# A scan, a key product and two logarithms change places between the output pass of one recurrence head and the start of the next

**Profiler page.** How to read it: one execution, slowest core, us unless ns; L and a number is a source line. 1 busy time by engine, 2 the same in 40 slices (tenths; PEclk the granted TensorE clock), 3 DMA queues, 4 the chain that set the end, 5 groups by cost and what they waited for, 6 DMA issues and landing times.

```text
span 1246.7 us, 17615 instructions; the slowest of 8 cores (1236.7 to 1246.7 us)
## 1 busy us (share of the span) xinstructions
PE 1164.6 (93%) x7032; PEld 579.4 (46%) x7032; DVE 773.2 (62%) x1205; ACT 531.0 (43%) x931; POOL 176.4 (14%) x193
## 2 busy tenths in 40 slices
PE   5889989888877989999999999999999999999997
PEld 3444447454544544444444444544444444444443
DVE  6876577767675144444444469975474655653688
ACT  3466697676775465222222247722303021123332
POOL 1000000311113012444444320000000000000000
PEclk9899989979998989999999999999999999999998
DMA  8823520111015258333333166080422322220122
GB/s 174 232 95 100 136 55 2 18 18 21 15 18 101 69 76 185 73 73 72 73 72 72 68 165 156 1 124 13 68 34 42 57 39 34 34 34 1 52 102 118
DMA packets 43509, 90.10 MB, mean 72 GB/s; under 512 B 2722, under 2 KB 25634, under 8 KB 41764
## 3 DMA queue, kind: packets, MB, share of 16 engines
q0 software_dynamic: 30768, 39.85, 21.4%
q1 hardware_dynamic: 12660, 49.14, 11.4%
HBM read 115.71 MB, written 13.11 MB: 103 GB/s over the span
## 4 chain that ended last, share of the span: by engine, by line
PE 78%; ACT 9%; DVE 6%; DMA 4%; issue 2%; SPq 0%; POOL 0%; DVEq 0%; ACTq 0%; POOLq 0%
PE pp L1141 18%; PE pp L1152 17%; PE pp L1102 13%; PE pp L1107 7%; PE pp L898 6%; ACT big L1162 5%; PE pp L798 3%; PE pp L1124 3%; PE pp L895 2%; DVE big L1497 2%; PE pp L794 2%; PE pp L852 1%; DMA big<-w_nv 1%; PE pp L791 1%; DMA big<-mem 1%
## 5 line engine op out<-in xcount | busy, mean ns | idle before, releaser
L1162 ACT ACTIVATE big<-pp 128x512 f32<-128x512 f32 (+6 forms) x476 | 316.5, 686 | 602.2 <-PE pp L1141 264.9
L1497 DVE TENSOR_TENSOR big<-pp,big 128x512 f32<-128x512 f32 (+2 forms) x480 | 319.4, 672 | 318.1 <-ACT big L1162 131.9
L1141 PE MATMUL pp<-big 128*128 128x512 bf16 x1024 | 224.0, 379 | 0.3 <-ACT big L1162 0.3
L1152 PE MATMUL pp<-big 128*128 128x512 bf16 x1024 | 222.5, 379 | 0.0
L1102 PE MATMUL pp<-big 128*128 128x512 bf16 x768 | 181.4, 379 | 1.2 <-ACT big L1162 1.2
L1152 PEld LDWEIGHTS pp<-big 128*128 128x128 bf16 x1024 | 100.1, 98 | 120.9
L1141 PEld LDWEIGHTS pp<-big 128*128 128x128 bf16 x1024 | 99.7, 98 | 118.4 <-ACT big L1162 0.5
L1102 PEld LDWEIGHTS pp<-big 128*128 128x128 bf16 x768 | 75.1, 98 | 91.7 <-issue 1.3
L898 PE MATMUL pp<-big 128*128 128x512 bf16 x448 | 108.0, 390 | 3.9 <-ACT big L1162 3.9
L1107 PE MATMUL pp<-big 128*128 128x512 bf16 x384 | 98.6, 379 | 0.0
L1162 ACT ACTIVATE big<-big 128x8 f32<-128x8 f32 (+4 forms) x76 | 74.5, 1022 | 19.5 <-DVE big L1778 17.4
(11 more groups left out here) (125 smaller groups left out, 1123.3 us busy)
## 6 DMA issues: line engine op xcount, KB each, us to landing
big<-x SPq DMA_DIRECT2D x32, 512.0 KB, 6.6
big<-w_ff POOLq DMA_DIRECT2D x16, 1024.0 KB, 9.7
y<-big SPq DMA_DIRECT2D x25, 512.0 KB, 2.7
big<-nab SPq DMA_DIRECT2D x8, 1232.0 KB, 6.0
big<-w_mg POOLq DMA_DIRECT2D x8, 768.0 KB, 8.9
big<-y SPq DMA_DIRECT2D x9, 512.0 KB, 15.5
big<-w_hgs POOLq DMA_DIRECT2D x16, 256.0 KB, 4.1
big<-lnp SPq DMA_DIRECT2D x6, 512.0 KB, 8.0
```

The costliest lines, as they stand in the source:

```text
L1141: pe.go(e.matmul(out=bk, lhsT=w1[g % 2][:, kc, fb * 128:(fb + 1) * 128], rhs=x1T[:, kc, tb * 512:(tb + 1) * 512], start=(kc == 0), stop=(k ...
L1152: pe.go(e.matmul(out=bk, lhsT=hT[g_ % 3][:, fb, i * 128:(i + 1) * 128], rhs=w2[g_ % 3][:, fb, hf * 512:(hf + 1) * 512], start=(g_ == g and ...
L1162: act.go(e.activation(out=out, in_=in_, func=func, scale=scale), s)
L1497: dve.go(e.tensor_tensor(out=out, in0=in0, in1=in1, op=op), s)
```

**Timings so far.**

| | us |
|---|---|
| median of 3 runs | 1249.45 |
| lowest run | 1248.65 |
| the profiled execution, its own time | 1247.71 |
| the profiled execution, span of its slowest core | 1246.7 |
| spans of its eight cores | 1236.7 to 1246.7 |
| matrix engine (PE) busy in the span | 1164.6 (93%) |
| VectorE (DVE) busy | 773.2 (62%) |
| ScalarE (ACT) busy | 531.0 (43%) |
| GpSimd (POOL) busy | 176.4 (14%) |

**Task.**

```python
q = silu(hq); v = hi
def gates(fpre, lb):
    f = lb + (1.0 - lb) * sigmoid(fpre)
    k = (1.0 - lb) * sigmoid(-fpre)
    return k, log(f)
# one direction, chunk by chunk of 64 tokens; b = cumsum(g) within the chunk
a = einsum('bhtk,bhtsk,bhsk->bhts', q, exp(b_t - b_s) where s <= t, k)
o = einsum('bhts,bhsv->bhtv', a, v) + einsum('bhtk,bhkv->bhtv', q * exp(b), state)
state = exp(b_last) * state + einsum('bhsk,bhsv->bhkv', k * exp(b_last - b), v)
# both directions added
o = o * rsqrt(mean(square(o)) + RMS_EPS)
o = o * norm_g * silu(hog)
```

**Change tried.** In the output pass of head h (for h = 0, 1, 2) ScalarE takes the logarithms of two halves of the next head's gates before the first squares, as before, and those of the other two between and behind the evictions of the output gate and the second `hg_X`. `hg_X` of half (1,0) leaves the output pass for the start of the next head. On VectorE the scan of half (1,0) stands two steps later, and the scan of half (0,1) and the key product of half (1,0) stand at the start of the next head, the product behind `hg_on`.

```diff


@@ -1367,8 +1367,9 @@
                 if h >= 1:
                     hg_sq(h - 1, 3)
                     hg_rms(h - 1, 3)
+                    hg_X(h, 1, 0)
+                    hg_E(h, 1, 0)
                     hg_X(h, 0, 1)
-                    hg_E(h, 1, 0)
                     hg_E(h, 0, 1)
                 for x in hg_alpha(h):
                     if x[0] == "T" and (h >= 1 or x[1] >= 2):
@@ -1377,19 +1378,20 @@
                         hg_evict(x[1], x[2], x[3])
                 if h < 3:
                     act.wait_ge(v_qt, 4 * h + 4)
-                    for d, j in HALVES:
-                        hg_G_half(h + 1, d, j)
+                    hg_G_half(h + 1, 0, 0)
+                    hg_G_half(h + 1, 1, 1)
                     hg_sq(h, 0)
                     hg_rms(h, 0)
                     hg_X(h + 1, 0, 0)
                     for n in range(4):
                         hg_evict(HGO, h, n)
+                    hg_G_half(h + 1, 1, 0)
                     hg_X(h + 1, 1, 1)
+                    hg_G_half(h + 1, 0, 1)
                     hg_sq(h, 1)
                     hg_rms(h, 1)
                     hg_E(h + 1, 0, 0)
                     hg_E(h + 1, 1, 1)
-                    hg_X(h + 1, 1, 0)
                     hg_sq(h, 2)
                     hg_rms(h, 2)
                     for n in hg_late_v.get(("beta", h), ()):
@@ -1708,7 +1710,9 @@
                     if s < 7:
                         hg_states(h, 2 * s + 1)
                     if h >= 1 and s == 0:
+                        hg_scan(h, 0, 1)
                         hg_on(h - 1, 3)
+                        hg_kt(h, 1, 0)
                         hg_kt(h, 0, 1)
                     if h >= 1 and s in (1, 2):
                         hg_y(h - 1, s + 1)
@@ -1720,21 +1724,17 @@
                     if more and m in (1, 2):
                         hg_scan(h + 1, *HALVES[m - 1])
                     if m == 3:
-                        if more:
-                            hg_scan(h + 1, 1, 0)
                         hg_on(h, 0)
                     if more and m == 4:
                         hg_kt(h + 1, 0, 0)
-                        hg_scan(h + 1, 0, 1)
                     if m == 5:
                         hg_y(h, 0)
                         if more:
+                            hg_scan(h + 1, 1, 0)
                             hg_kt(h + 1, 1, 1)
                         hg_on(h, 1)
                     if m == 6:
                         hg_y(h, 1)
-                    if more and m == 7:
-                        hg_kt(h + 1, 1, 0)
                 hg_on(h, 2)
             hg_y(3, 2)
             hg_on(3, 3)
```

**Forecast.** The prediction took the matrix engine to wait for ScalarE and VectorE around the change. Its terms, 4.3 + 2.4 + 2 - 3 = +5.7 us, gave 1255 us, range 1247 to 1261.

**After the run.** New time over old: 1.0061, so slower.

The changed kernel took 1257.44 us (median of 4 runs, 1256.87 to 1258.23) against 1250.17 us for the kernel before in the same runs: a ratio of 1.0061, with a 95% interval of 1.0041 to 1.0082. The changed kernel is slower by about 7.6 us (0.61% of 1250; by the interval 5.1 to 10.3 us), a change that lies clear of the noise and within 2%.

The account below looks back on a forecast made before the run.

Parts of the forecast that it names:

- the wait that it rested on: Start of a head: third key product behind the normalization awaiting a transpose, ScalarE's last exponential behind it; 4.3 and 2.4 us.
- four terms: Parts of the predicted sum: 4.3 us at head 1, 2.4 at head 2, 2 at head 3, minus 3 in output passes.
- Head 1: Start of head 1: ScalarE's group of exponentials ends at 273.75 instead of 269.44, 4.3 us later, and the matrix engine pays.
- Head 2: Start of head 2: ScalarE's group of exponentials ends at 328.75 instead of 326.35, 2.4 us later, and the matrix engine pays.
- Head 3: Start of head 3: last product slips about 3 us, behind it the memory tokens' load; perhaps 2 us show.
- The output passes: Transitions between heads: earlier evictions and work moved out were allowed a gain of 1 us each, 3 us in all.
- The first evictions: Output pass: first output-gate evictions come about 1.5 us earlier; most of it is handed back at the second squares.
- No table load was added: Output pass: moving two of four logarithms behind the evictions, ahead of the second squares, adds no table load.
- The strongest way to the other side: Transpose moves forward with earlier evictions, a higher clock keeps matrix work short, only gains remain: 1244 us; no separate chance given.

**Why the prediction was right, and where its steps were not.**

The main cause of the measured 7.6 us: one exponential of ScalarE, exp(-b) of half (1,0), one of the four halves of the next head's gates, and the key product of VectorE that needs it were moved from the output pass to the start of the next head, onto the chain through ScalarE for which the matrix engine waits at the start of heads 1 and 2. These two stretches, each from VectorE's first copy of a state to the first mask of the output pass, took 34.30 and 34.33 us instead of 30.11 and 30.31. With the exponential and the product put back into the output pass, and the scan and the logarithms left where the change put them, they took 30.35 us each and the kernel 1250.33 us, 1.0008 of the kernel before. With the logarithms put back instead the kernel took 1259.57 us.

The predicted time was 1255 us, a loss of 5.7 us, and the measured loss was 7.6 us. The direction was right, and so was the wait that it rested on: the product behind a normalization that waits for a transpose, the last exponential behind the product, the matrix engine behind that. What the longer wait does to the clock was missing, and of the four terms only that of head 2's wait came out as it was worked out.

- Head 1, predicted 4.3 us later by that wait. The stretch grew by 4.19 us, but otherwise composed, so the agreement is luck: the start of the value projection moved by 2.56 us (from 7.23 to 9.79 us after the first copy of a state, medians of the cores), and the other 1.63 us are the lower clock behind it. The term was worked out from an execution (core 0) in which the transpose began 4.9 us after the first copy, as the projections ahead of it had run at a low clock, 0.50 from 260 to 265 us; after the change it began 3.2 us after it on all cores. In the execution before the change that was read, the matrix engine did not wait for the query eviction at head 1 at all; the row from which the prediction had that wait was one of head 2. Kernel before, core 0, head 1's value projection, without idle time ahead of it:

```profile
271.70 1.91 PE L883 MATMUL pp<-big 128*128 128x256 bf16 x16
```

- Head 2, predicted 2.4 us: the start of the value projection moved by 2.35 us, as forecast. The stretch grew by 4.02 us. The term left out what the longer idle time does: after 3.81 us of idleness the matrix engine ran at a granted clock of 0.63, where it had had 1.00 after 1.45 us, and that cost another 1.66 us.
- Head 3, predicted 2 us through a later load of the memory tokens. Not seen: that stretch took 34.00 us before and 34.59 after, and its spread over the cores (30.4 to 37.3 us) is far larger. The load was indeed issued 2.7 us later, near the 3 us forecast, but it then took less long. On core 0 it had been issued 4.7 us after the first copy of a state and was waited for for 12.11 us; after the change these were 7.4 and 8.41 us, so it landed 15.8 us behind that mark instead of 16.8. Why it took less long was not tried. The chain of waits of the kernel after, core 0:

```profile
390.12 8.41 DMA big<-mem
```

- The output passes, predicted to gain 1 us each, 3 us in all: this step failed. They changed by -0.75, +0.89 and -0.10 us. The first evictions did come earlier and the matrix engine's wait at the output-gate projections fell from 3.9 to 1.0 us. But, as the prediction itself said, the two logarithms handed behind the evictions stand ahead of ScalarE's squares of the second block of outputs. The second normalization, which needs these squares, was about as late as before, and the matrix engine spent the time gained waiting for its transpose (15.0 us in the three passes instead of 4.8 to 8.2, by core). The logarithms are not all of that: with all four back in front the engine still waited 10.7 us there. In the changed kernel a scan and a key product stand ahead of the second normalization on VectorE, and they ended at 256.49 us, where the normalization, behind the squares too, began at 256.67. The exponential and the product that left the passes did shorten two of them, by less than the exponential's 1.06 us: with them put back the passes took 25.61, 26.67 and 25.61 us, against 25.18, 26.66 and 24.78 without.

So the sum came close in part by luck. A gain of 3 us that did not come and the clock, some 1.6 us at each of two heads, were missing from the loss; 2 us at head 3 and 1.7 us of waiting at head 1 were too much in it.

No table load was added, as predicted: a pass has three in either kernel, and none stands between the logarithm at 251.72 us, the exponential at 252.87 and the logarithm at 253.82 of the changed kernel. The Trainium skill, page "ScalarE: Activation LUTs", section "What ACT_TABLE_LOAD costs", gives 1283 ns for the load, which the trace bears out (1.28 us), and a drain of about 1380 ns besides. The trace differs there: after the load that began at 332.13 us the eviction started at 333.43, 0.02 us after the load's end. The measurement decides: a switch cost 1.3 us in this kernel.

The strongest way to the other side was that the transpose at a head's start moves forward and a higher clock leaves only gains. At head 1 it did move forward, to 3.2 us after the first copy of a state from 4.0 to 4.9 us on seven cores; at head 2 it began after 3.2 us in either kernel. That VectorE's wait for it there fell from 2.84 to 0.55 us is not the transpose: the moved scan of 2.37 us now fills that time. Nothing was gained, because behind the transpose the normalization (0.69 us) and the product (1.22 us) kept the last exponential waiting for 1.29 us at both heads.

**What to carry to other kernels.**

Work that is moved out of a crowded stage must be priced where it arrives: an exponential of 1.06 us and its key product, which took 0.4, 0.0 and 0.8 us in the three output passes, cost 4.0 us at the start of each of two heads, in front of an eviction that the matrix engine waited for. When one engine's operation waits for another engine's, look at what stands ahead of it in that program: one normalization ahead of one key product, exchanged, gave back about half of the loss (1253.79 us against 1257.44). And count idle time of the matrix engine at more than its length where the clock falls behind it: at head 2, 2.36 us more of it cost 4.02 us.

**What the runs showed of the hardware that I had not expected.**

Whether the clock fell after an idle time was not a matter of the length of that time alone. With the key product and the normalization exchanged, an idle time of 2.75 us at the start of head 2 left the value projection at 1.92 us on all eight cores; in the changed kernel one of 3.81 us brought it to 3.00 to 3.36 us on all eight. At the start of head 1 of the exchanged kernel, 2.72 to 2.75 us of idleness brought 2.57 to 3.29 us on six cores, 2.69 us of it 2.52 us on one more, and 2.47 us on the last left it at 1.92 us. So 1.06 us less waiting was worth 2.73 us for head 2 (34.33 to 31.60) and 1.03 us for head 1 (34.30 to 33.27). Why the same 2.75 us ended differently for the two heads was not tried. On core 2 the engine had been busy for 7.20 of the 10 us ahead of the projection at head 1, where the clock fell, and for 6.87 of them at head 2, where it stayed, at granted clocks of 0.96 and 1.00.
